# SwiGLU feed-forward, first layer: high and low token parts moved in one 512-column matmul, with a new product order and a transfer-summed weight

**Trace summary.** How to read it: one execution, slowest core, us unless ns; L and a number is a source line. 1 busy time by engine, 2 the same in 40 slices (tenths; PEclk the granted TensorE clock), 3 DMA queues, 4 the chain that set the end, 5 groups by cost and what they waited for, 6 DMA issues and landing times.

```text
span 2823.9 us, 42359 instructions
## 1 busy us (share of the span) xinstructions
PE 2769.5 (98%) x16311; PEld 2446.5 (87%) x16311; DVE 2036.8 (72%) x3061; ACT 1044.3 (37%) x1788; POOL 563.3 (20%) x471
## 2 busy tenths in 40 slices
PE   7999999999999999999999999999999999999997
PEld 6888778888888888888878999999999999788886
DVE  6544476677655555555687888898889888788887
ACT  6201254444421322211144444444444445343334
POOL 0100033343320554411000122122212221010000
PEclk9999999999999999999999999999999999999999
DMA  7532233322333445544344454655455548889882
GB/s 234 167 94 75 71 89 94 93 77 79 85 102 104 108 116 154 147 115 112 90 138 127 123 158 130 166 149 157 130 166 151 157 129 279 278 288 311 284 266 93
DMA packets 528678, 415.62 MB, mean 147 GB/s; under 512 B 12420, under 2 KB 472056, under 8 KB 522616
## 3 DMA queue, kind: packets, MB, share of 16 engines
q1 hardware_dynamic: 509680, 381.85, 45.4%
q0 software_dynamic: 5344, 10.49, 2.3%
q10 hardware_dynamic: 13480, 20.91, 2.1%
HBM read 354.22 MB, written 58.98 MB: 146 GB/s over the span
## 4 chain that ended last, share of the span: by engine, by line
PE 85%; DVE 6%; ACT 3%; DMA 2%; issue 2%; POOL 1%; ACTq 0%; DVEq 0%; POOLq 0%
PE banks L871 12%; PE banks L873 12%; PE banks L872 12%; PE banks L1261 10%; PE banks L1260 10%; PE banks L1259 10%; PE banks L1320 4%; PE banks L1321 4%; PE banks L1322 4%; PE banks L1034 1%; PE banks L1091 1%; PE banks L1092 1%; PE banks L1093 1%; PE banks L1065 1%; PE banks L1050 1%
## 5 line engine op out<-in xcount | busy, mean ns | idle before, releaser
L1337 DVE CAST w_hi<-raw 128x512 fp32r<-128x512 f32 x424 | 227.2, 536 | 365.2 <-PE banks L873 297.8
L871 PE MATMUL banks<-act_hi,w_hi 128*128 128x512 f32 (+1 forms) x1232 | 489.6, 397 | 0.4 <-ACT gates L2020 0.4
L873 PE MATMUL banks<-act_hi,w_lo 128*128 128x512 f32 (+1 forms) x1232 | 481.4, 391 | 0.0
L872 PE MATMUL banks<-act_lo,w_hi 128*128 128x512 f32 (+1 forms) x1232 | 481.4, 391 | 0.0
L1259 PE MATMUL banks<-t_hi,wf_hi 128*128 128x256 f32 x1312 | 371.3, 283 | 0.0
L1260 PE MATMUL banks<-t_lo,wf_hi 128*128 128x256 f32 x1312 | 371.3, 283 | 0.0
L1261 PE MATMUL banks<-t_hi,wf_lo 128*128 128x256 f32 x1312 | 371.3, 283 | 0.0
L1339 DVE TENSOR_TENSOR w_lo<-raw,w_hi 128x512 fp32r<-128x512 f32 x424 | 318.8, 752 | 14.6
L1261 PE MATMUL banks<-tok_hi,wf_lo 128*128 128x256 f32 x984 | 278.5, 283 | 0.0
L1260 PE MATMUL banks<-tok_lo,wf_hi 128*128 128x256 f32 x984 | 278.5, 283 | 0.0
L1259 PE MATMUL banks<-tok_hi,wf_hi 128*128 128x256 f32 x984 | 278.5, 283 | 0.0
(11 more groups left out here) (317 smaller groups left out, 5638.7 us busy)
## 6 DMA issues: line engine op xcount, KB each, us to landing
raw_f<-in_w_ffn_in_dram SPq DMA_DIRECT2D x82, 1024.0 KB, 8.8
raw<-in_w_in_dram SPq DMA_DIRECT2D x68, 1024.0 KB, 5.6
h_full<-hidden_blocks SPq DMA_DIRECT2D x35, 1024.0 KB, 8.3
wo_raw<-in_w_ffn_out_dram SPq DMA_DIRECT2D x32, 1024.0 KB, 10.0
hidden_blocks<-tok_lo SPq DMA_DIRECT2D x44, 512.0 KB, 5.9
raw<-in_w_mix_out_dram SPq DMA_DIRECT2D x16, 1024.0 KB, 6.1
hidden_blocks<-h_hi SPq DMA_DIRECT2D x22, 384.0 KB, 2.5
hidden_blocks<-h_lo SPq DMA_DIRECT2D x22, 384.0 KB, 3.2
```

Of the source, the lines that this page charges most:

```text
L871: pe.matmul(dst, w_hi[:, q, j, 0:m], hi, start=first, stop=False)
L872: pe.matmul(dst, w_hi[:, q, j, 0:m], lo, start=False, stop=False)
L873: return pe.matmul(dst, w_lo[:, q, j, 0:m], hi, start=False, stop=last)
L1337: dve.tensor_copy(w_hi[:, q, :, 0:width], src).then_inc(hi_done, 1)
```

**Old kernel.**

| | before |
|---|---|
| time, median of 3 runs | 2824.07 us (2822.73 to 2825.37) |
| the profiled execution's own time | 2825.7 us |
| its span | 2823.9 us |
| granted TensorE clock, mean | 0.996 |
| busy: PE / PEld / DVE / ACT / POOL | 2769.5 / 2446.5 / 2036.8 / 1044.3 / 563.3 us |
| unit matmuls (three lines of `unit`), first to last start | 1546.0 to 2372.4 us |

**Reference program.**

```python
hf = rmsnorm(x, norm_ffn_g[l])                         # 512 x 2048
gt, up = jnp.split(hf @ w_ffn_in[l], 2, axis=-1)       # 2048 x (2 * 5632)
x = x + (jax.nn.silu(gt) * up) @ w_ffn_out[l]
return rmsnorm(x, norm_final_g)
```

**Modification.** High and low parts of the tokens (and of their block sums) now lie side by side in one tile, so the stationary high weights are used once, for one matmul of 512 columns that writes a whole PSUM bank (high half and low half), followed by the matmul of 256 columns with the low weights into the first half. A unit has 16 matmuls in place of 24, and each result has two halves that DVE adds when it joins. The seven units come in another order, with other joins; three ACT copies of a whole bank take the place of two of half a bank. The first weight sum of each pair (`s1`), except the first pair's, is no longer made by DVE: SP loads one half of the up weights into `s1` and POOL issues a second transfer that adds the other half. The block sums move from POOL to DVE. Loads in the second layer's first steps are reordered.

```diff
-        tok_hi = at("tok_hi", [P, DK, T], F32R, B2)
-        tok_lo = at("tok_lo", [P, DK, T], F32R, C + 8 * KIB)
+        tok_hl = at("tok_hl", [P, 2, 10 * KIB], F32R, B2 - 8 * KIB)
+        tok_hi, tok_lo = (tok_hl[:, w, 2 * KIB:].rearrange("p (k t) -> p k t", t=T) for w in range(2))
...
-        t_hi = [at(f"t_hi{k}", [P, 4, HT], F32R, t_at[k][0]) for k in range(HK)]
-        t_lo = [at(f"t_lo{k}", [P, 4, HT], F32R, t_at[k][1]) for k in range(HK)]
+        t_hl = [at(f"t_hl{k}", [P, 2, (t_at[k][1] - t_at[k][0]) // 4], F32R, t_at[k][0]) for k in range(HK)]
+        t_hi, t_lo = ([t_hl[k][:, w, 0:4 * HT].rearrange("p (a t) -> p a t", t=HT) for k in range(HK)] for w in range(2))
...
+                if p > 0:
+                    sp.wait_ge(f_lo, 7 * (p - 1) + 2)
+                    sp.dma_start(s1[:].rearrange("p (k n) -> p k n", n=P), fi_v[:, 0:HK, FF + (PLAIN + p) * P:FF + (PLAIN + p + 1) * P]).then_inc(s1_copied, 16)
...
-            def unit(p, j, dst, start, hi, lo):
-                g = 7 * p + j
+            def unit(p, pos, dst, start, both):
+                g = 7 * p + pos
                 pe.wait_ge(f_lo, g + 1)
                 w_h, w_l = wf_hi[g % 3], wf_lo[g % 3]
                 for k in range(HK):
                     last = k == HK - 1
-                    pe.matmul(dst, w_h[:, k], hi(k), start=start and k == 0, stop=False, skip_group_check=True)
-                    pe.matmul(dst, w_h[:, k], lo(k), start=False, stop=False, skip_group_check=True)
-                    mm = pe.matmul(dst, w_l[:, k], hi(k), start=False, stop=last, skip_group_check=True)
+                    pe.matmul(dst, w_h[:, k], both(k), start=start and k == 0, stop=False, skip_group_check=True)
+                    mm = pe.matmul(dst[:, 0], w_l[:, k], both(k)[:, 0], start=False, stop=last, skip_group_check=True)
                 mm.then_inc(f_unit, 1)
             def turned_sum(x):
-                return (lambda k: t_hi[k][:, x]), (lambda k: t_lo[k][:, x])
+                return lambda k: t_hl[k][:, :, x * HT:(x + 1) * HT]
             def token(half, rows):
-                return (lambda k: tok_hi[:, half * HK + k, rows * HT:(rows + 1) * HT]), (lambda k: tok_lo[:, half * HK + k, rows * HT:(rows + 1) * HT])
+                first = 2 * KIB + half * HK * T + rows * HT
+                return lambda k: tok_hl[:, :, first + k * T:first + k * T + HT]
             for p in range(PAIRS):
                 r = p % 2
-                bx, by, bz = (bank[2 * m + r][:, 0:HT] for m in (1, 2, 3))
-                wait(pe, joined, join_at(Z0, p - 2))
-                unit(p, 0, bz, True, *token(0, 0))
+                bx, by, bz = (bank[2 * m + r].rearrange("p (h t) -> p h t", h=2) for m in (1, 2, 3))
+                wait(pe, joined, join_at(C21, p - 2))
+                unit(p, 0, bx, True, token(0, 0))
                 if p == 0:
                     pe.wait_ge(t_lo_done, HK)
-                wait(pe, joined, join_at(C21, p - 2))
-                unit(p, 1, bx, True, *turned_sum(1))
-                wait(pe, joined, join_at(C12, p - 2))
-                unit(p, 2, by, True, *turned_sum(0))
-                pe.wait_ge(joined, join_at(U2, p))
-                unit(p, 3, bx, False, *turned_sum(2))
-                pe.wait_ge(p_kept, 2 * p + 1)
-                unit(p, 4, bz, False, *token(1, 0))
-                pe.wait_ge(joined, join_at(U3, p))
-                unit(p, 5, bx, False, *turned_sum(3))
-                pe.wait_ge(p_kept, 2 * p + 2)
-                unit(p, 6, by, False, *token(1, 1))
+                wait(pe, joined, join_at(D12, p - 2))
+                unit(p, 1, by, True, turned_sum(0))
+                pe.wait_ge(p_kept, 3 * p + 1)
+                unit(p, 2, bx, False, turned_sum(1))
+                wait(pe, joined, join_at(C11, p - 2))
+                unit(p, 3, bz, True, token(1, 0))
+                pe.wait_ge(p_kept, 3 * p + 3)
+                unit(p, 4, bx, False, turned_sum(2))
+                pe.wait_ge(p_kept, 3 * p + 2)
+                unit(p, 5, by, False, token(1, 1))
+                pe.wait_ge(joined, join_at(D22, p))
+                unit(p, 6, bx, False, turned_sum(3))
...
-            def sum1(p):
-                wait(dve, f_lo, 7 * (p - 1) + 3)
+            def sum1():
+                dve.wait_ge(f_landed[0], landed_pair(0))
+                dve.tensor_tensor(s1[:], block(0, 1, 0), block(0, 1, 1), ALU.add).then_inc(sums_done, 1)
+            def sum2(p):
+                wait(dve, f_lo, 7 * p - 1)
                 dve.wait_ge(f_landed[p % 2], landed_pair(p))
-                dve.tensor_tensor(s1[:], block(p, 1, 0), block(p, 1, 1), ALU.add).then_inc(sums_done, 1)
-            def sum2(p):
-                wait(dve, f_lo, 7 * p)
-                dve.wait_ge(sums_done, sum_at(1, p))
+                if p == 0:
+                    dve.wait_ge(sums_done, sum_at(1, 0))
+                else:
+                    dve.wait_ge(s1_added, 16 * p)
                 dve.tensor_tensor(s2[:], s1[:], block(p, 0, 0), ALU.subtract).then_inc(sums_done, 1)
             def sum3(p):
-                dve.wait_ge(sums_done, sum_at(1, p))
                 dve.tensor_tensor(block(p, 1, 0), block(p, 0, 0), block(p, 1, 0), ALU.subtract).then_inc(sums_done, 1)
             def sum4(p):
-                dve.wait_ge(f_lo, 7 * p + 2)
+                dve.wait_ge(f_lo, 7 * p + 3)
                 dve.wait_ge(sums_done, sum_at(2, p))
                 dve.tensor_tensor(s2[:], s2[:], block(p, 0, 1), ALU.subtract).then_inc(sums_done, 1)
             def unit_low(g):
-                p, j = divmod(g, 7)
-                src = (block(p, 0, 0), s2[:], s1[:], block(p, 1, 0), block(p, 0, 1), block(p, 1, 1), s2[:])[j]
+                p, pos = divmod(g, 7)
+                src = (block(p, 0, 0), s1[:], s2[:], block(p, 0, 1), block(p, 1, 0), s2[:], block(p, 1, 1))[pos]
...
+            def block_sums(n):
+                dve.wait_ge(z_done, 2 * n + 2)
...
+            def c21(p):
+                bx = bank[2 + p % 2]
+                dve.wait_ge(f_unit, 7 * p + 7)
+                dve.tensor_reduce(z_up[:, 0:HT] if natural(p) else z_up[:, HT:T], bx.rearrange("p (h t) -> p t h", h=2), AX.X, ALU.add).then_inc(joined, 1)
             for p in range(PAIRS):
                 r = p % 2
...
+                bx, by, bz = (bank[2 * m + r].rearrange("p (h t) -> p h t", h=2) for m in (1, 2, 3))
+                first, second = (0, 1) if natural(p) else (1, 0)
+                p1, u2 = corners[:, first], corners[:, second]
+                def ahead(pos):
+                    g = 7 * p + pos + 2
                     if g < UNITS:
                         unit_low(g)
                     else:
                         out_low(g)
+                if p > 0:
+                    c21(p - 1)
                 ahead(0)
+                sum4(p)
+                ahead(1)
+                sum3(p)
+                ahead(2)
                 if p >= 3 and p % 2 == 1:
                     block_sums_low((p - 3) // 2)
...
                 ahead(3)
+                if p >= 2 and p % 2 == 0:
+                    block_sums(p // 2 - 1)
+                dve.wait_ge(p_kept, 3 * p + 1)
                 dve.wait_ge(f_unit, 7 * p + 4)
...
+                dve.tensor_tensor(p1, p1, bz, ALU.add).then_inc(joined, 1)
+                ahead(4)
+                if p >= 2 and p % 2 == 0:
+                    blocks_low(p // 2 - 1)
+                dve.wait_ge(p_kept, 3 * p + 2)
+                dve.wait_ge(f_unit, 7 * p + 5)
+                dve.tensor_tensor(p5, bx, p5, ALU.subtract).then_inc(joined, 1)
+                dve.wait_ge(joined, join_at(D22, p))
                 if p == 0:
                     dve.wait_ge(ff_done, PLAIN)
                 wait(dve, z_done, p)
...
+                dve.tensor_tensor(z_up[:, second * HT:second * HT + HT], p5[:, 0], p5[:, 1], ALU.add).then_inc(joined, 1)
+                ahead(5)
                 if p + 1 < PAIRS:
                     sum2(p + 1)
                 else:
                     out_sum1(0)
...
+                dve.wait_ge(p_kept, 3 * p + 3)
                 dve.wait_ge(f_unit, 7 * p + 6)
...
+                dve.tensor_tensor(u2, u2, by, ALU.subtract).then_inc(joined, 1)
+                dve.wait_ge(joined, join_at(D12, p))
+                dve.tensor_tensor(z[:].rearrange("p (c t) -> p c t", c=2), corners[:, :, 0], corners[:, :, 1], ALU.add).then_inc(joined, 1)
+                if p == 0:
+                    dve.tensor_copy(rms_swapped[:, 0], ffn_rms_bc[:, HT:T]).then_inc(rms_turned, 1)
+                    dve.tensor_copy(rms_swapped[:, 1], ffn_rms_bc[:, 0:HT]).then_inc(rms_turned, 1)
+                    dve.wait_ge(rms_turned, 2)
                 if p == PAIRS - 1:
                     out_sum2(0, 0)
                 ahead(6)
                 if p == PAIRS - 1:
                     out_sum3(0, 0)
...
+                dve.wait_ge(joined, join_at(JOIN, p))
```

(123 more changed lines are left out.)

**Forecast.** The prediction took TensorE to bound the stage, with the added work on a chain through POOL. Its sum was 2824 - 32 (shorter slices) + 135 (waits) + 5 (DVE and small effects) = 2932 us, 8 in 10 between 2870 and 2995.

**After the run.** Run time went up by 8.0%.

| | before | after |
|---|---|---|
| time, median | 2824.72 us (2822.73 to 2825.89) | 3049.89 us (3045.43 to 3053.20) |
| span of the profiled execution | 2823.9 us | 3045.3 us |
| granted TensorE clock, mean | 0.996 | 0.962 |
| unit matmuls, first to last start | 1546.2 to 2372.4 us | 1546.3 to 2592.1 us |

The kernel became slower: the ratio is 1.0799, 95% interval 1.0785 to 1.0812. The stage of the units took 1045.8 us instead of 826.2; that is 219.6 of the 221.4 us by which the span grew, and the second layer behind it ends some 450 us later in both kernels.

What follows compares the result with a forecast made beforehand.

Steps and rivals of the forecast that it cites:

- The direction: For the whole kernel: slower at a chance of 0.87, faster 0.10, within 0.2% 0.03.
- the main cause: POOL's adding transfer for s1 waits on the previous block's stores; TensorE then waits in 19 even pairs, 135 us.
- the stores landing 19.5 us after the pair's begin: In an even pair the block's low part is stored at 16.3 us and lands 3.2 us later, at about 19.5.
- +108 us were predicted: The whole kernel's time was to go from 2824 to 2932 us.
- the price of a wait: TensorE waits some 7 us before the second unit in each of 19 even pairs, 135 us in all.
- The gain: In the unit stage a slice costs 0.346 instead of 0.360 us; over 2296 slices that removes 32 us.
- 5 us for DVE: Idle ends of DVE, whose work nearly fills the shorter pair, and small effects add 5 us.
- The adding transfer was taken as 6 us: POOL's 512 KB transfer into s1, in company of raw weight loads, takes 6 us and lands at 25.5.
- The wait was 7 us in the sum: The second unit would start at 22.2 us but its weights come at about 29.3; TensorE waits some 7 us.
- DVE's part behind it: After landing at 25.5, DVE makes s2 (1.22 us), two half-size joins and low weights (1.22): about 29.3.

**Why the time went the way of the prediction, and further.**

**The direction and the main cause were right.** The prediction said that POOL issues the transfer that adds the second half of the next pair's first weight sum (`s1`) only after waiting for the stores of the block before, that in even pairs these land too late, and that TensorE then waits for the weights made from the sum, 19 times. It did: 19 waits, 199.3 us in all. With nothing moved but POOL's issue of that transfer, ahead of those waits, all 19 vanished and the kernel took 2810.71 instead of 3049.89 us. So the order of waits on POOL's queue costs 239 us, which turns a gain of 0.5% into a loss of 8.0%. The chain was also placed well: the prediction had the stores landing 19.5 us after the pair's begin, and POOL was released some 19.1 us after it (2022.28 against 2003.2).

**The size was wrong: +108 us were predicted, +225 measured.** The step that failed is the price of a wait: the transfer behind it was taken too short, which is most of 199 us of waits in place of 135, and the slow matmuls behind it, 36 us, were put at nothing. The gain was also taken 17 us too large, and 5 us for DVE weren't there: 64 + 36 + 17 - 5 = 112 of the 117 us of the miss.

1. *The adding transfer was taken as 6 us.* In the even pairs it took 10.1 us on average from POOL's issue to DVE's start (9.4 to 11.5). SP sends 2 MB of raw weights right behind the block's store, so they are in flight together; with those weights held back until the transfer had landed it took 6.6 us, the waits of TensorE shrank from 199.3 to 122.7 us and the time to 2970.17 us. The prediction named the raw loads as company, yet gave a figure that fits the transfer alone. The Trainium skill's page "DMA: Bandwidth & Descriptors", section "Queues, rings and completion order", says that each transfer engine takes turns between the queues that have work for it; the 10.1 against 6.6 us agree with that.

2. *The wait was 7 us in the sum and 10.5 us in the trace (199.3 / 19).* The difference is that transfer, some 4 us longer. In the wait that was followed, TensorE ran out of work 0.5 us later than in the sum and POOL was released 0.4 us earlier, which took a little off again; DVE's part behind it, 3.8 us of sums, joins and low weights, was right (2031.94 to 2035.77).

3. *The clock was left out.* Behind the wait of 9.84 us that was followed in the trace the granted clock was 0.52, near the lower of its two levels (1.2 GHz of 2.4), for some 5 us: a slice of 512 and 256 columns took 0.64 us (from 2036.55 to 2037.19) instead of 0.353. The stage took 1045.8 us; without any wait it took 811 us. Of the 235 us between, 199 are waits, so about 36 us are left. Counted one by one, the slices right behind the waits that lasted over 0.5 us are 125, and they took 38 us more than at 0.353 us each. With no waits no matmul was slow. The Trainium skill's page "TensorE: Matmul & The Clock Gate", section "HAM oscillation — how this bites in real kernels", describes this pattern, a wait for a transfer after which the engine starts cold each time; the traces agree. That TensorE's idleness is the cause was tried: with 40 extra matmuls put into each wait, only 7 of the 19 were still followed by slow ones, and TensorE's busy time without the extra matmuls fell from 846.5 to 821 us, where 811 is the time without any wait. The kernel's time fell by only 11 us (the profiled stage by 6), as the extra matmuls and the waits left took 19 us more than the waits had.

4. *The gain was taken as 32 us and was 15 us (826.2 to 811 us).* The prediction added the spacing of a stream of 512-column matmuls, 0.226 us, to that of a stream of 256-column ones, 0.120 us. With the transfer issued early, the two in alternation cost 0.353 us together, not 0.346, in all 2296 slices. That the operand lies in two parts is not the reason: with one contiguous run of 512 columns the spacing was the same. Nor is it the alternation as such: in the changed kernel 9 of the 21 even pairs ran at 0.347 us, close to the sum that the prediction had made, and 12 at 0.353. The spacing changed almost only behind a long wait; what sets it stays open.

The prediction's 5 us for a DVE that nearly fills the pair were not seen: with the transfer issued early DVE was busy 92% of the time (91.9 of 100 us in two stretches) and TensorE did not wait for it in the stage. The reserve is small, though: with DVE making the sum itself the kernel took 2847.12 us, slower than before the change.

The forecast's sum by measured terms is 2824 - 15 + 199 + 36 = 3044 us, and the profiled span is 3045.3. The 36 us are the remainder of the stage, so this sum closes by itself; what checks it is the count of slow slices, 38 us (the pairs spaced at 0.347 us give some us back).

**What to carry to other kernels.**

A transfer issued from an engine's queue inherits every wait ahead of it in that queue, also those meant only for the work behind it; put its issue where its own inputs are ready. When a wait of TensorE is priced, add the slow matmuls behind it, and price a transfer by what else is in flight at that moment. The sum of spacings taken from uniform streams is only an estimate for a mixture of matmul sizes: here the mixture ran at that sum in some pairs and 2% above it in others, so read its spacing from its own trace, over many pairs.

**What the runs showed of the hardware that was not expected.**

- Alternating matmuls of 512 and 256 columns have two spacings at the full granted clock: 0.347 us a couple, as the 0.226 + 0.120 of uniform streams, and 0.353. In the changed kernel whole pairs ran at one or the other; without any wait it was 0.353 throughout, and whether the 512 columns were contiguous made no difference.
- With extra matmuls put into TensorE's waits, the clock fell 1.5 us after the restart behind a gap of only 2.2 us; the matmuls in between were at the fast spacing. Gaps of 1.85 to 3.02 us were followed by slow matmuls 7 times, gaps of 0.84 to 2.90 us were not 12 times, so the length of the gap alone doesn't decide it.
- A weight sum on DVE (`s2` less a block, 1024 elements in each of 128 rows, two inputs) took 2.18 to 2.21 us in the 40 pairs of the changed kernel in which POOL's product overlaps it, and 1.22 us in the one in which it doesn't. POOL and DVE share their way to the on-chip memory according to the Trainium skill's "GPSIMD Engine Reference", "Key points"; these times agree, but no run took POOL's product away.
